# A hybrid decoder layer: the first stage in blocks of four tiles between the first units, the conv blocks one unit later

## What was changed

The tiles of x are done in four blocks of four. Block 0 stands ahead of everything; blocks 1 to 3, and the `rates` of each block (the decays of its 512 tokens for all heads), are streams that `play` merges between the first units. There are four buffers for x instead of six, and several first-stage tiles now share memory with tiles of the units, so some first uses wait for the last tile. GpSimd takes the root (a multiply-add and a power of -0.5) in place of ScalarE's Ln and Exp and VectorE's multiply-add. Conv block m stands one unit later (`CS = 1`), the last one closer together (`LAST`). GpSimd adds the squares of o and q, and TensorE does one product with ones. The constants, and so the order on each engine, have other values.

```diff
-NXT = 6
...
-T = 21.92
...
-CONV = {"k": 6.47, "q": 6.83, "v": 17.01}
...
-BLOCK = (2.15, 10.48, 14.98, 18.01)
-STEP, TAP = 0.25, 0.27
...
-WINDOW, DECAY = 25.76, 23.39
...
-NORM_AT, ROOT_AT, OUT_AT = 87.72, 89.92, 93.78
-C_COPY, C_MUL, C_TAPS, C_GATE, C_SILU, C_MIX = 5.61, 7.86, 5.71, 5.85, 3.74, 18.93
...
-P_COPY, C_SILU_K, C_SILU_Q, C_SILU_V, Z_SILU = 0.78, 2.08, 1.04, 0.16, -0.46
...
-W_ROW, X_OUT, X_IN, X_OFF, UV_OUT, UV_IN, ROWS = 0.71, 12.52, 21.56, 15.0, 13.94, -8.56, -0.94
...
+CS = 1
+NXT = 4
...
+T = 21.91
...
+CONV = {"k": 4.97, "q": 5.0, "v": 16.66}
...
+BLOCK = (2.48, 11.18, 13.93, 17.89)
+STEP, TAP = 0.27, 0.37
...
+WINDOW, DECAY = 25.61, 23.12
...
+NORM_AT, ROOT_AT, OUT_AT = 89.19, 93.13, 94.66
+C_COPY, C_MUL, C_TAPS, C_GATE, C_SILU, C_MIX = 4.5, 7.07, 5.58, 5.33, 5.87, 3.73
...
+P_COPY, C_SILU_K, C_SILU_Q, C_SILU_V, Z_SILU = 1.19, 1.95, -1.23, -0.24, 2.21
...
+W_ROW, X_OUT, X_IN, X_OFF, UV_OUT, UV_IN, ROWS = 4.55, 12.08, 19.86, 22.17, 16.02, -8.95, 1.13
...
+FIRST = (-5.7, 17.11, 33.41)
+FT = 2.54
...
+RATES = (6.75, 31.25, 52.86)
...
+N_SUM = -6.49
+LAST = 3.87
...
...
+def block_at(m, i):
+
+    return T * (m + CS) + (BLOCK[i] if m < NU - 1 else LAST * i)
+
+
+def first_at(b, i):
+
+    return FIRST[b - 1] + FT * i if b else FT * (i - 4) - 4.0
+
+
+def rates_at(b):
+
+    return RATES[b - 1] if b else -1.0 - R_ROWS
+
+
 def out_at(t, half):
 
     return OUT + OUT_T * (t + half / 2)
+
+
+def decay_at(n):
+
+    return max(T * (n - 1) + DECAY, rates_at(n) + R_ROWS + F_ROWS) if n < 4 else T * (n - 1) + DECAY
 
 
...
@@ sync
+            def tiles(b):
+
+                for i in range(4):
+                    yield first_at(b - 1, i) + F_SCALE + 0.5
+                    sp.wait_ge(hb_ok, 4 * b - 4 + i + 1)
+                    sp.dma_start(out=xt[i][:], in_=x_d[tok(4 * b + i), :]).then_inc(x_in[i], 16)
+
+            def rates(b):
+
+                yield rates_at(b) + R_ROWS
+                sp.wait_ge(gt_ok, b + 1)
+                sp.dma_start(out=scr_g[8 * b:8 * b + 8, :].rearrange("n (t k) -> (n t) k", t=4), in_=gT).then_inc(g_out, 16)
 
             def decay_rows(n):
 
+                hd, b = divmod(n, 4)
                 if n >= 2:
-                    yield T * (n - 2) + WINDOW + ROWS + W_ROW
+                    at = T * (n - 2) + WINDOW + ROWS + W_ROW
+                    yield at if n >= 4 else max(at, rates_at(b) + R_ROWS + 1.0)
                     sp.wait_ge(ec_ok, n - 1)
                 else:
-                    yield T * (n - 3)
-                sp.dma_start(out=Grow[n % 2][:], in_=scr_g[n:n + 1, :].partition_broadcast(128)).then_inc(gr_in[n % 2], 16)
+                    yield rates_at(b) + R_ROWS + 1.0
+                if n < 4:
+                    sp.wait_ge(g_out, 16 * (n + 1))
+                row = 8 * b + hd
+                sp.dma_start(out=Grow[n % 2][:], in_=scr_g[row:row + 1, :].partition_broadcast(128)).then_inc(gr_in[n % 2], 16)
 
...
@@ gpsimd
+            def root(t):
+
+                pool.wait_ge(sq1_ok, t + 1)
+                own.up(pool.tensor_scalar(out=st1[:, t, 1:2], in0=st1[:, t, 0:1], scalar1=1.0 / D, scalar2=EPS, op0=ALU.mult,
+                                          op1=ALU.add))
+                own.wait(pool)
+                pool.tensor_tensor(out=st1[:, t, 3:4], in0=st1[:, t, 1:2], in1=mhalf[:], op=ALU.pow).then_inc(rs1_ok, 1)
+
+            def tiles(b):
+
+                for i in range(4):
+                    yield first_at(b, i) + F_ROOT
+                    root(4 * b + i)
+
+            def first_groups():
+
+                for i in range(4):
+                    yield T * (CS - 1) + 4.0 * i - 3.0
+                    load_group(0, (1, 2, 0, 3)[i])
+
+            def sums(n):
+
+                yield T * n + NORM_AT + N_SUM
+                pool.wait_ge(q2_ok, n + 1)
+                pool.wait_ge(o2_ok, n + 1)
+                pool.tensor_tensor(out=o2[:], in0=o2[:].bitcast(F32), in1=q2[:].bitcast(F32), op=ALU.add).then_inc(sum_ok, 1)
+
             for s in "kq":
                 load_head(0, s)
-            load_group(0, 1)
-            load_head(0, "v")
-            load_group(0, 2)
-            load_head(0, "z")
-            load_group(0, 0)
-            load_group(0, 3)
+            for t in range(4):
+                root(t)
+            for s in "vz":
+                load_head(0, s)
             pool.wait_ge(c_sp, N_SP)
...
@@ tensor
-            pe.wait_ge(idb_ok, 1)
-            for t in range(NT):
-                pv = PB[t % 2][:, :].bitcast(BF16)
+            def turn(t):
+
+                pv = PB[5 + t % 2][:, :].bitcast(BF16)
                 pe.wait_ge(hb_ok, t + 1)
                 if t >= 2:
                     pe.wait_ge(hTa_ok, t - 1)
@@ -703,27 +776,45 @@
                     i = pe.transpose(out=pv[:, tok(c)], in_=hb[t % 2][:, tok(c)], identity=identb[:])
                 i.then_inc(hp_full, 1)
 
+            def tiles(b):
+
+                for i in range(4):
+                    yield first_at(b, i) + F_TURN
+                    turn(4 * b + i)
+
+            pe.wait_ge(idb_ok, 1)
+            for t in range(4):
+                turn(t)
             pe.wait_ge(c_pool, N_POOL)
-            for t in range(NT):
-                pe.wait_ge(hTa_ok, t + 1)
-                pe.wait_ge(hTd_ok, t + 1)
-                for c in range(8):
-                    i = pe.matmul(PB[5][:, t * 16:(t + 1) * 16], lhsT=hT[:, c, tok(t)], rhs=wsm[:, c, :],
-                                  start=(c == 0), stop=(c == 7))
-            i.then_inc(bg_mm, 1)
+            pe.wait_ge(ones_ok, 1)
+            pe.wait_ge(c_sp, N_SP)
             pe.wait_ge(idr_ok, 1)
 
-            def decays():
-                g3f = g3[:].rearrange("p h t -> p (h t)")
-                yield 3.0
-                pe.wait_ge(c_sp, N_SP)
-                pe.wait_ge(ones_ok, 1)
-                pe.wait_ge(g3_ok, 8)
-                pe.matmul(PB[6][:, 0:128], lhsT=ltri[:], rhs=g3f, start=True, stop=True)
-                pe.matmul(PB[6][:, 128:256], lhsT=ones[:], rhs=g3f, start=True, stop=True).then_inc(gc_mm, 1)
-                yield 6.0
-                pe.wait_ge(gc_ok, 2)
-                pe.transpose(out=PB[7][:, 0:128], in_=gc[:].rearrange("p h t -> p (h t)"), identity=ident[:]).then_inc(gt_mm, 1)
+            def rates(b):
+
+                yield rates_at(b)
+                pe.wait_ge(hTa_ok, 4 * b + 4)
+                pe.wait_ge(hTd_ok, 4 * b + 4)
+                if b:
+                    pe.wait_ge(bg_ok, b)
+                for i in range(4):
+                    if i:
+                        yield rates_at(b) + STEP * i
+                    for c in range(8):
+                        m = pe.matmul(PB[7][:, i * 16:(i + 1) * 16], lhsT=hT[:, c, tok(4 * b + i)], rhs=wsm[:, c, :],
+                                      start=(c == 0), stop=(c == 7))
+                m.then_inc(bg_mm, 1)
+                yield rates_at(b) + R_SUM
+                pe.wait_ge(g3_ok, b + 1)
+                if b:
+                    pe.wait_ge(gc_ok, 2 * b)
+                pe.matmul(PB[7][:, 64:96], lhsT=ltri, rhs=g3, start=True, stop=True)
+                pe.matmul(PB[7][:, 96:128], lhsT=ones, rhs=g3, start=True, stop=True).then_inc(gc_mm, 1)
+                yield rates_at(b) + R_TURN
+                pe.wait_ge(gc_ok, 2 * b + 2)
+                if b:
+                    pe.wait_ge(gt_ok, b)
+                pe.transpose(out=PB[7][0:32, 128:256], in_=gc[:, b, :, :].rearrange("p h t -> p (h t)"), identity=ident[:]).then_inc(gt_mm, 1)
 
...
-                pe.wait_ge(q2_ok, n + 1)
-                pe.matmul(bank(key)[:, :], lhsT=onesr[:], rhs=q2[:], start=True, stop=False)
-                pe.wait_ge(o2_ok, n + 1)
-                filled(key, pe.matmul(bank(key)[:, :], lhsT=onesr[:], rhs=o2[:], start=False, stop=True))
+                pe.wait_ge(sum_ok, n + 1)
+                filled(key, pe.matmul(bank(key)[:, :], lhsT=onesr[:], rhs=o2[:], start=True, stop=True))
 
...
@@ scalar
-            def squares(t):
+            def square_sum(t):
+                if t:
+                    act.wait_ge(sq1_ok, t)
                 act.wait_ge(x_in[t % NXT], 16 * (t // NXT + 1))
-                act.activation(out=junk[:], in_=xt[t % NXT][:], func=AF.Square, accum_out=st1[:, t, 0:1]).then_inc(sq1_ok, 1)
-                act.wait_ge(ms1_ok, t + 1)
-                own.up(act.activation(out=st1[:, t, 2:3], in_=st1[:, t, 1:2], func=AF.Ln))
-                own.wait(act)
-                act.activation(out=st1[:, t, 3:4], in_=st1[:, t, 2:3], func=AF.Exp, scale=-0.5).then_inc(rs1_ok, 1)
+                act.activation(out=junk, in_=xt[t % NXT][:], func=AF.Square, accum_out=st1[:, t, 0:1]).then_inc(sq1_ok, 1)
 
             def turned_in(t):
-                pv = PB[t % 2][:, :].bitcast(BF16).rearrange("p (c n) -> p c n", c=8)
+                pv = PB[5 + t % 2][:, :].bitcast(BF16).rearrange("p (c n) -> p c n", c=8)
                 act.wait_ge(hp_full, t + 1)
```

(218 more changed lines are left out.)

114 lines of the change are left out of this document (44 added, 70 removed).

## What the kernel has to compute

```python
def hybrid_layer(x, ...):                       # x: (8, 2048, 1024)
    h = rmsnorm(x, norm_in_w)
    proj = h @ w_in                             # 1024 -> 8208 columns
    qkv, z_g, b_g, a_g, gate_b, gate_c, h_c, z_c = split(proj)
    qkv = silu(causal_depthwise_conv(qkv, conv_qkv_w))        # 4 taps
    q, k, v = split(qkv)                                      # 8 heads of 128
    q = l2norm(q) * 128 ** -0.5; k = l2norm(k)
    beta = sigmoid(b_g)
    g = -exp(A_log) * softplus(a_g + dt_bias)
    # S_t = a_t S_{t-1} (I - beta_t k_t k_t^T) + beta_t k_t v_t^T, o_t = q_t S_t, by chunks
    o = gated_delta_rule_chunked(q, k, v, g, beta)
    o = rmsnorm(o, gdn_norm_w) * silu(z_g)
    y_c = gate_b * (causal_depthwise_conv(gate_c * h_c, conv_w) + conv_b) * silu(z_c)
    return x + concatenate([o, y_c]) @ w_out

def reference(x, ...):
    return rmsnorm(hybrid_layer(x, ...), final_norm_w)
```

## Baseline

| what | value |
|---|---|
| time, median of 3 runs | 999.4 us (997.87 to 1001.46) |
| the profiled execution's own time | 995.07 us |
| its span, slowest core | 993.5 us |
| spans of the 8 cores | 976.9 to 993.5 us |
| granted clock, mean of each core | 0.978 to 0.989 |
| TensorE busy | 896.1 us (90%) |
| VectorE busy | 638.4 us (64%) |
| ScalarE busy | 556.6 us (56%) |
| GpSimd busy | 504.6 us (51%) |

### Profiler output for the unedited kernel

The page is one execution under the profiler, slowest core; times in us unless marked ns, Lnnn a source line. Parts: engine busy times, 40 slices in busy tenths (PEclk is TensorE's granted clock), DMA queues, the critical chain, the costliest instruction groups (busy, mean ns, idle before and its releaser), DMA issues.

```text
span 993.5 us, 18456 instructions; the slowest of 8 cores (976.9 to 993.5 us)
## 1 busy us (share of the span) xinstructions
PE 896.1 (90%) x5445; PEld 611.4 (62%) x5445; DVE 638.4 (64%) x1478; ACT 556.6 (56%) x1088; POOL 504.6 (51%) x1370
## 2 busy tenths in 40 slices
PE   0269999999999989999899999998999999599996
PEld 0145566677667757776677667766776777365442
DVE  1464667777767767777777777775777777154433
ACT  3456456666656656666566666665666666243221
POOL 2203657666756665567666765775567555300000
PEclk9999999999999989999999999998999999699999
DMA  9721155124411641144124612461144112756763
GB/s 199 196 69 47 34 69 90 39 44 90 80 29 50 85 68 39 40 90 83 29 54 82 121 44 47 76 122 38 41 84 88 40 40 45 182 183 186 227 226 135
DMA packets 114369, 87.72 MB, mean 88 GB/s; under 512 B 73280, under 2 KB 90464, under 8 KB 114272
## 3 DMA queue, kind: packets, MB, share of 16 engines
q1 hardware_dynamic: 101904, 65.53, 25.3%
q0 software_dynamic: 12368, 21.01, 14.1%
HBM read 80.19 MB, written 27.33 MB: 108 GB/s over the span
## 4 chain that ended last, share of the span: by engine, by line
PE 60%; POOL 12%; DMA 9%; DVE 7%; issue 5%; SPq 3%; ACT 3%; DVEq 0%; POOLq 0%; ACTq 0%
PE p_pb L180 59%; POOL s_UVb L171 4%; POOL s_tw L171 3%; DMA s_ml<-scr_mix 3%; DMA s_Xb<-scr_x 2%; SPq L464 2%; DVE s_acc L168 1%; DVE s_Xf L174 1%; DMA s_xt<-x 1%; ACT s_junk L156 1%; POOL s_dgq L168 1%; DMA scr_uv<-s_UVb 1%; DMA scr_mix<-s_mo 1%; POOL s_mc L171 1%; POOL s_dgk L168 1%
## 5 line engine op out<-in xcount | busy, mean ns | idle before, releaser
L180 PE MATMUL p_pb<-s_hT,s_wc 128*128 128x512 bf16 x1024 | 324.1, 390 | 0.7 <-DVE s_acc L171 0.7
L180 PE MATMUL p_pb<-s_hT,s_wh 128*128 128x512 bf16 x1024 | 310.3, 392 | 0.0
L171 POOL TENSOR_TENSOR s_tw<-s_Xb,s_UVb 32x15 f32<-32x15 f32 (+7 forms) x480 | 137.2, 286 | 118.4 <-DMA s_Xb<-scr_x 84.2
L171 POOL TENSOR_TENSOR s_UVb<-s_UVb,s_tw 32x15 f32<-32x15 f32 (+7 forms) x480 | 149.0, 310 | 37.6
L180 PEld LDWEIGHTS p_pb<-s_hT,s_wh 128*128 128x128 bf16 x1024 | 91.5, 99 | 80.2 <-issue 15.6
L180 PEld LDWEIGHTS p_pb<-s_hT,s_wc 128*128 128x128 bf16 x1024 | 90.1, 98 | 69.6 <-issue 1.7
L180 PE MATMUL p_pb<-s_wo,s_ml 128*128 128x512 bf16 x512 | 121.2, 385 | 11.3 <-DMA s_ml<-scr_mix 11.3
L171 DVE TENSOR_TENSOR s_Vs<-p_pb,s_sk 128x512 fp32r<-128x512 f32 x32 | 22.1, 692 | 144.8 <-PE p_pb L180 144.8
L156 ACT ACT_TABLE_LOAD x67 | 86.0, 1283 | 2.3 <-PEq L190 1.1
L180 PEld LDWEIGHTS p_pb<-s_wo,s_ml 128*128 128x128 bf16 x512 | 46.6, 99 | 64.8 <-issue 14.8
L162 ACT ACTIVATE s_yv<-p_pb,s_pk 128x128 fp32r<-128x128 f32 x128 | 47.8, 373 | 62.7 <-PE p_pb L180 62.6
(11 more groups left out here) (141 smaller groups left out, 2272.9 us busy)
## 6 DMA issues: line engine op xcount, KB each, us to landing
s_xt<-x SPq DMA_DIRECT2D x16, 512.0 KB, 11.4
s_wh<-wsg POOLq DMA_DIRECT2D x32, 256.0 KB, 4.5
s_wc<-wsg POOLq DMA_DIRECT2D x32, 256.0 KB, 7.3
s_Grow<-scr_g SPq DMA_DIRECT2D x32, 256.0 KB, 3.5
scr_x<-s_Xf SPq DMA_DIRECT2D x32, 256.0 KB, 2.5
s_xr<-x SPq DMA_DIRECT2D x16, 512.0 KB, 5.4
s_ml<-scr_mix SPq DMA_DIRECT2D x16, 512.0 KB, 6.7
y<-s_yt SPq DMA_DIRECT2D x16, 512.0 KB, 3.2
```

Of the source, the lines that this page charges most:

```text
L171: return self.issued(self.engine.tensor_tensor(**operands))
L180: return self.issued(self.engine.matmul(out, **operands))
```

## On the chip

The edit cost 1.6% of the run time.

The changed kernel took 1014.04 us (median of 4 runs, 1010.38 to 1015.85), against 998.63 us for the kernel before on the same chip: a ratio of 1.0158, 95% interval 1.0101 to 1.0215. It is slower by about 16 us, where 962 us was forecast.

The account below looks back on a forecast made before the run. TensorE was taken as the bound, almost always busy after the front. From 999.4 us: minus 42 (front), plus 15 (moved work), minus 12.5 (products), minus 3 (tail) gives 957; plus 5 gives 962 us, range 946 to 982.

Parts of the forecast that it names:

- The span is the start of the dense stretch, TensorE's work after it and a few waits.: Whole kernel: TensorE, almost always busy from 78.4 us, was taken as the bound; span is dense start, its work, few waits.
- The dense stretch starts at 36 us, 42 us earlier.: Front: with twelve of sixteen tiles moved out, TensorE's dense work would start at about 36 us instead of 78.4, 42 less.
- 15 us of moved work: TensorE after the front: 12 us of transposes and about 3 us of small rate products come back, adding 15 us.
- One product with ones instead of two saves 12.5 us.: TensorE in every unit: one product with ones fewer takes away 0.39 us a unit, 12.5 us over 32.
- The last conv block fills the tail, 3 us.: Tail: the last conv block a unit later gives work where TensorE waited 11.3 us for mix tiles; 3 us saved.
- Table loads from 67 to 130.: ScalarE: q's SiLU between exponentials and root may add 82 us of loads, mostly hidden; 5 added, including GpSimd's sum.
- The other side.: Units: table loads and GpSimd's sum stretch each of 32 by over 1.4 us, about 1005 us; chance of slower 0.04.

## Review

### Why the prediction was wrong

**The main cause.** The change was slower because ScalarE came to wait in nearly every unit (30 of 32) for VectorE's decay matrix (`s_td`, four operations a unit), and this wait lay in a loop that set the unit's length: TensorE's scan, ScalarE's square of o, VectorE's list up to `s_td`, ScalarE's list from the exponential `s_Dm` to the SiLU of k and q, TensorE again. With one constant moved, so that `s_td` stands ahead of the gating product `s_og` in VectorE's list, the same kernel took 982.4 us, 0.9871 of the kernel before, instead of 1014.0 us and 1.0158. Plain units (the third and fourth of each head) went from 24.4 to 23.5 us, and ScalarE's wait for `s_td`, 25.4 us in 300, was gone.

`s_td` had stood behind `s_og` before the change too. What the new order did is to put `s_Dm` earlier in ScalarE's list, and GpSimd's two 128x512 operations beside `s_td`, whose four operations then took 3.2 us a unit instead of 1.2. With the order constants of the kernel before, and all else of the change kept, `s_td` took 1.2 us again and plain units 23.3 us, though one unit in each head became longer by another operation and the time stayed at 1014.2 us. Which of the two did more is not shown by a run; by an estimate from the measured times the 2.0 us of stretch cover the wait of 1.6 us alone.

**"The span is the start of the dense stretch, TensorE's work after it and a few waits."** This is the step that failed. It held TensorE's 90% busy time to be the bound of every unit, and the other engines' order to be free. TensorE was busy for 23.6 us a unit before and after, yet the 27 units from unit 4 to unit 31 took 678.0 us instead of 658.8. The forecast had them some 10 us shorter (0.39 x 27), so this term alone was off by 30 us. Before, the plain unit took 23.4 us, TensorE's own time, and a loop through the other engines of 24.4 us was enough to take over.

**The dense stretch starts at 36 us, 42 us earlier.** The start was right: the first projection came at 33 us. The saving was not: before, TensorE had begun the projections at 69 us and not at 78.4, so the lead was 35.6 us. That the new stretch was dense was wrong. From the first projection to the SiLU of z in unit 4 the kernel took 128.8 us against 103.5, +25.3, where 15 us of moved work was counted, and by then only 10.3 us of the lead was left. In unit 0 TensorE waited 11.5 us, for a copy of VectorE that was queued behind `s_td`, which waited for the decay rows to land. Taking that copy ahead of `s_td` won 4.9 us at unit 0 and had lost 5.5 us by unit 4 (1017.3 us, ratio 1.0198). So the first units have more than one such wait; which of them is the least that must remain was not settled.

**One product with ones instead of two saves 12.5 us.** Mis-sized. With `s_td` moved ahead, one product and the sum gave plain units of 23.49 us, two products 23.73: 0.24 us a unit instead of 0.39. Over the 27 units it was 2.8 us in all, and the ratios of 0.9871 and 0.9878 can't be told apart. Inside the loop the sign turned: two products and no sum took 1005.2 us, ratio 1.0097 against 1.0158. There VectorE's copy of two columns in the loop took 158 ns instead of the 622 ns beside GpSimd's sum, and the plain unit was 0.37 us shorter.

**The last conv block fills the tail, 3 us.** Wrong in sign. From the SiLU of z in the last unit to the last output matmul it took 157.8 us against 147.7. With the conv blocks back in their own unit this was 149.5 us (1002.3 us in all, ratio 1.0079). On the slowest core TensorE waited 11.6 us for the mix tiles against 11.3 before, and 5.5 us with the blocks back; the moved block was work added behind the last unit, and no filling.

**Table loads from 67 to 130.** Wrong: 75. The modelled time of q's SiLU lies ahead of k's, but both are in one stream, and a stream keeps its own order, so q's follows k's at once and the exponentials stay together. Such a reading of constants has to be made with the rule of `play`, the function that merges the streams into one list.

**The other side.** The forecast named as the strongest way to a slower kernel that each unit would be stretched by over 1.4 us through table loads and the sum, ending at 1005 us. The stretch came, 1.0 us in a plain unit, with a front and a tail that gave less than counted: 10.3 us of lead at unit 4, 19.2 us lost in the 27 units and 10.1 us behind them. The sum on GpSimd had about 0.4 us of the plain unit's stretch while the loop was there, the table loads none (24 in the middle 300 us before and after), and the rest was the wait for `s_td`, which the forecast had not looked at: the chain of the kernel before was read for its front only. Even with that wait gone the ratio was 0.9871, where 962 us would be 0.963; what is left of the gap lies mostly in the front and the tail.

### What to carry to other kernels

When a change comes with a new order of instructions on every engine, don't price it by the work of the busiest engine: follow one steady unit around all engines, ask which loop closes in nearly the unit's time, and see what each engine now runs beside the others; here TensorE's 23.4 us and the loop's 24.4 us were 4% apart. Work that is moved out of an idle front returns in stages that have no free time on the other engines, and a piece moved behind the last unit is added to the end. After moving work, look for an operation that one engine newly waits for every unit, and try it earlier in its list before judging the structure.

### What the runs showed of the hardware that was not expected

- VectorE's operations are stretched by GpSimd's by whole operations. One form of `s_td` takes 338 to 1358 ns in the kernel after, mean 657 ns, and 343 to 464 ns where it was moved away from GpSimd's 128x512 operations, which take about 1.27 us. This agrees with the Trainium skill, "SBUF — State Buffer", section "Who interferes with whom": by that page a VectorE instruction with two SBUF inputs contends with a GpSimd instruction that reads SBUF, one in a two-port mode contends with GpSimd too, and the one that is issued second is blocked until the first has ended.
- The stretch can be longer than one GpSimd operation. With the changed kernel in the order constants of the kernel before (1014.2 us) a multiply-add of 128x512 took 4.28 us, where the same operation took 0.60 us on average in the changed kernel, and it ended 0.3 us after GpSimd had finished six operations in a row (four of 128x128 in 1.41 us, two of 128x512 in 1.26 us each).
- The granted clock fell while TensorE stood idle in the new front, and was still low when it came back. Windows of the kernel after (length; busy of PE, PEld, DVE, ACT, POOL; PEclk; DMA share; GB/s):

```profile
40.00:50.00 10.00, 3.57 (x26) 2.47 (x26) 1.85 (x3) 5.41 (x8) 2.98 (x6) 0.83 0.70 79
50.00:60.00 10.00, 4.02 (x42) 2.58 (x43) 1.48 (x5) 1.04 (x2) 0.00 (x0) 0.50 0.72 161
```

  TensorE stood from 44.4 to 56.0 us. From 50 to 60 us the granted clock was 0.50, the lower of its two levels (1.2 GHz), and projection matmuls from 56.2 us on took 0.59 us, where one before the wait took 0.38 us. So this wait cost more than its own length.
